# A first token tile in four pieces, products pass by pass, and row roots applied after the banks are emptied

**Trace summary.** One profiled execution on the slowest core, in us unless ns is written; L12 is line 12 of the kernel. 1 busy time (PEld: TensorE's weight loads), 2 busy tenths in 40 slices (PEclk: granted clock), 3 DMA queues, 4 the chain that ended last, 5 costly groups with the idle time before them and its releaser, 6 DMA issues.

```text
span 501.5 us, 6869 instructions; the slowest of 8 cores (499.6 to 501.5 us)
## 1 busy us (share of the span) xinstructions
PE 493.1 (98%) x2522; PEld 407.8 (81%) x2522; DVE 357.1 (71%) x507; ACT 316.1 (63%) x458; POOL 91.6 (18%) x59
## 2 busy tenths in 40 slices
PE   7999999999999999999999999999999999999997
PEld 4998877788888888788788878887887677888885
DVE  3885779795524403728778677679898899999992
ACT  3955896995320133342352568798997679988880
POOL 1000100000004335555322129950000000000000
PEclk9999999999999999999999999999999999999999
DMA  8952566999233212252161249979899999999971
GB/s 230 314 186 105 151 195 175 319 283 308 93 98 102 77 50 65 87 152 81 41 166 47 84 75 286 311 225 308 274 321 291 339 338 284 341 339 320 317 246 42
DMA packets 30659, 101.17 MB, mean 202 GB/s; under 512 B 5649, under 2 KB 6161, under 8 KB 30626
## 3 DMA queue, kind: packets, MB, share of 16 engines
q1 hardware_dynamic: 30626, 100.74, 64.6%
HBM read 99.08 MB, written 0.60 MB: 199 GB/s over the span
## 4 chain that ended last, share of the span: by engine, by line
PE 80%; DVE 9%; ACT 5%; DMA 3%; issue 2%; SPq 1%; DVEq 0%; ACTq 0%
PE bank L303 61%; DMA xt<-xt 3%; PE bank L1640 3%; PE bank L1623 3%; DVE wl L280 2%; DVE xsum L972 1%; PE bank L319 1%; PE bank L1593 1%; ACT wh L268 1%; PE bank L1220 1%; DVE hL L965 1%; ACT ge L799 1%; PE bank L659 1%; PE bank L1597 1%; PE bank L657 1%
## 5 line engine op out<-in xcount | busy, mean ns | idle before, releaser
L280 DVE TENSOR_TENSOR wl<-stage,wh 128x1024 fp32r<-128x1024 f32 (+1 forms) x125 | 148.8, 1228 | 27.7 <-ACT wh L268 27.1
L268 ACT CAST wh<-stage 128x1024 fp32r<-128x1024 f32 (+1 forms) x140 | 142.0, 1045 | 33.0 <-PE bank L303 31.9
L303 PE MATMUL bank<-wh,hH 128*128 128x512 f32 (+3 forms) x272 | 105.7, 388 | 2.3 <-DVE hL L958 0.9
L303 PE MATMUL bank<-wh,hL 128*128 128x512 f32 (+3 forms) x272 | 102.8, 378 | 0.0
L303 PE MATMUL bank<-wl,hH 128*128 128x512 f32 (+3 forms) x272 | 102.5, 377 | 0.0
L280 POOL TENSOR_TENSOR wl<-stage,wh 128x1024 fp32r<-128x1024 f32 x30 | 72.1, 2417 | 29.3 <-ACT wh L268 27.9
L303 PEld LDWEIGHTS bank<-wh,hH 128*128 128x128 f32 x272 | 51.6, 190 | 12.2 <-DVE wl L280 1.9
L303 PEld LDWEIGHTS bank<-wl,hH 128*128 128x128 f32 x272 | 51.6, 190 | 8.8
L303 PEld LDWEIGHTS bank<-wh,hL 128*128 128x128 f32 x272 | 51.7, 190 | 6.6 <-issue 0.2
L303 PE MATMUL bank<-hH,wh 128*128 128x512 f32 x128 | 51.3, 401 | 0.0
L303 PE MATMUL bank<-hH,wl 128*128 128x512 f32 x128 | 50.0, 391 | 0.0
(11 more groups left out here) (340 smaller groups left out, 847.8 us busy)
## 6 DMA issues: line engine op xcount, KB each, us to landing
stage<-w_up SPq DMA_DIRECT2D x32, 512.0 KB, 18.1
stage<-w_down SPq DMA_DIRECT2D x32, 512.0 KB, 19.1
stage<-w_mg SPq DMA_DIRECT2D x24, 512.0 KB, 8.0
stage<-w_gv SPq DMA_DIRECT2D x8, 512.0 KB, 17.9
stage<-w_gk SPq DMA_DIRECT2D x8, 512.0 KB, 6.1
stage<-w_sk SPq DMA_DIRECT2D x8, 512.0 KB, 3.7
stage<-w_sv SPq DMA_DIRECT2D x8, 512.0 KB, 3.6
table<-bias_rev SPq DMA_DIRECT2D x8, 512.0 KB, 5.6
```

Source lines behind the costliest of these rows:

```text
L268: ins = eng.copy(dst, src)
L280: eng.tensor_tensor(WL[x_.part][:, :, 0:n], staged(x_), WH[x_.part][:, :, 0:n].bitcast(F32), ALU.subtract).then_inc(w_low[x_.part], 1)
L303: last = pe.matmul(dst, lhs, rhs, start=(j == 0 and n == 0), stop=(j == g.nslots - 1 and n == 5))
```

**Starting point.**

| | before |
|---|---|
| median of three runs, us | 502.92 |
| profiled execution, us | 503.26 |
| span of the profiled core (core 7, slowest of 8), us | 501.5 |
| spans of the eight cores, us | 499.6 to 501.5 |
| TensorE (PE) busy | 493.1 us, 98% |
| weight loads (PEld) busy | 407.8 us, 81% |
| VectorE (DVE) busy | 357.1 us, 71% |
| ScalarE (ACT) busy | 316.1 us, 63% |
| GpSimd (POOL) busy | 91.6 us, 18% |
| chain that ended last, by engine | PE 80%, DVE 9%, ACT 5%, DMA 3%, issue 2% |
| mean granted TensorE clock, cores 0 to 7 | 1.000 0.996 0.999 1.000 1.000 0.996 1.000 0.997 |

**Task.**

```python
def _rms(x, g):
    return x * lax.rsqrt(jnp.mean(x * x, axis=-1, keepdims=True) + RMS_EPS) * g

h = _rms(x, ln_mix_g[l])                 # 1024 tokens x 1024
proj = h @ w_in[l]
(gq, gk, gv, ga, gr, sq, sk, sv, nq, nkc, nvc, nks, nvs, nkw, nvw, ngate, mgate) = jnp.split(proj, ...)
log_a = log_sigmoid(ga @ w_a2 + b_a) / 16          # in _gla
ks = _rms(ks, k_g); kw = _rms(kw, k_g)             # in _nsa, over 64 columns
k_cmp = compress(nkc, ...); v_cmp = compress(nvc, ...)
```

**Patch.**

1. The first k-tile of tokens and the weights of slot 0 are one input `first`, loaded in four pieces: gains, weights of k-tile 0 and token tiles 0 and 1; token tiles 2 and 3; token tiles 4 to 7; weights of k-tile 1. The second token k-tile comes in two halves. High and low parts are formed piece by piece.
2. In slots 0, 1 and 2 the products run by passes (high by high over the token tiles, then the weights' low part, then the tokens' low part), each pass waiting only for what it reads. Slot 3 stays tile by tile.
3. The square sums go to bank 4, after that bank has been emptied: four token tiles ahead of the last unit of slot 3, four after the first unit of GV.
4. Banks are emptied unscaled. VectorE then multiplies the roots into the gate columns (128x128) and `kcn` (128x1024), and GpSimd into the key and value columns of `kv`, ahead of its copies for the bucket table. VectorE subtracts `lowT` and splits slot 6 ahead of the squares of the keys; the branch gate takes its root in the sigmoid's scale. 9 idle products replace 12.

```diff
-            IDLE_PRODUCTS = 12
+            IDLE_PRODUCTS = 9
@@ SyncE
-                sp.dma_start(first_in[:, 0:KT + FIRST], w["first_half"]).then_inc(first_tokens_in, 16)
-                sp.dma_start(first_in[:, KT + FIRST:KT + 2 * FIRST], w["second_half"]).then_inc(w_loaded[slots[0].stage], 16)
-                column_tiles(1, 2)
+                for n, (a, b) in enumerate(FIRST_GROUPS):
+                    cols = slice(FIRST_TOKENS + a * P if n else 0, FIRST_TOKENS + b * P)
+                    sp.dma_start(first_in[:, cols], w["first"][:, cols]).then_inc(first_in_sems[n], 16)
+                cols = slice(FIRST_TOKENS + S, FIRST_TOKENS + S + KVA.ncols)
+                sp.dma_start(first_in[:, cols], w["first"][:, cols]).then_inc(w_loaded[slots[0].stage], 16)
+                sp.dma_start(xt[1][:, 0:HALF], w["xt"][P:2 * P, 0:HALF]).then_inc(xt_in[1], 16)
+                sp.dma_start(xt[1][:, HALF:S], w["xt"][P:2 * P, HALF:S]).then_inc(second_half_in, 16)
@@ GpSimd
+                pool.wait_ge(scaled, 2)
+                both = kv[:, :, KV_KS:KV_GA]
+                pool.tensor_tensor(both, both, with_dim(r_key, 2, 2 * ND), ALU.mult).then_inc(kv_scaled, 1)
+                both = kv[:, WT0:NT, KV_KW:KV_NG]
+                pool.tensor_tensor(both, both, with_dim(r_key[:, WT0:NT], 2, 2 * ND), ALU.mult).then_inc(kv_scaled, 1)
@@ TensorE
-                pe.wait_ge(first_low, 1)
-                for i in range(NT):
-                    pe.wait_ge(x_low, 1 + i // 4)
-                    product_unit(pe, KVA, 0, i, hH, hL, (0,))
+                pe.wait_ge(first_high, 1)
+                pe.wait_ge(x_high, 1)
+                one_pass(0, 0, (0, 2), WH, hH)
+                pe.wait_ge(x_high, 2)
+                one_pass(0, 0, (2, 4), WH, hH)
+                pe.wait_ge(first_low, 1)
+                one_pass(0, 0, (0, 4), WL, hH)
...
+                for j in (1, 2):
+                    x_ = slots[j]
+                    for k in range(2):
+                        pe.wait_ge(w_high[x_.part], x_.split)
+                        pe.wait_ge(x_high, 2 * j + k + 4)
+                        one_pass(j, k, (0, NT), WH, hH)
+                        pe.wait_ge(w_low[x_.part], x_.split)
+                        one_pass(j, k, (0, NT), WL, hH)
+                        pe.wait_ge(x_low, 2 * j + k + 4)
+                        last = one_pass(j, k, (0, NT), WH, hL)
+                    last.then_inc(w_used, 1)
+                pe.wait_ge(x_low, KT + 3)
+                for i in range(NT):
+                    if i == NT - 1:
+                        square_sums(0)
+                    product_unit(pe, KVA, 3, i, hH, hL)
+                for i in range(4):
+                    product_unit(pe, GV[0], 0, i, hH, hL)
+                    if i == 0:
+                        square_sums(1)
                 for t in range(ACT_TILES, NT):
                     wait_emptied(pe, KVA, t)
+                pe.wait_ge(scaled, 1)
                 for i in range(2):
                     gates_low_turned(i)
+                pe.wait_ge(scaled, 2)
@@ ScalarE
-                roots.guess(act)
-                act.wait_ge(r_ok, 2)
                 for t in range(ACT_TILES):
-                    act.activation(kcn[:, t, :], b[:, 0:CMP_W], ACT.Copy, scale=r_key[:, t:t + 1])
+                    act.copy(kcn[:, t, :], b[:, 0:CMP_W])
...
                 high(act, 5)
+                roots.guess(act)
@@ VectorE
                 low(dve, 4)
-                dve.wait_ge(ss_full, 1)
+                for t in range(ACT_TILES, NT):
+                    b = wait_bank(dve, KVA, t)
+                    n = kv_width(t)
+                    dve.tensor_copy(kcn[:, t, :], b[:, 0:CMP_W])
+                    empties(dve.tensor_copy(kv[:, t, 0:n], b[:, CMP_W:CMP_W + n]), KVA, t)
+                low(dve, 5)
+                dve.wait_ge(ss_full, 2)
                 roots.mean_square(dve)
                 roots.refine(dve)
...
+                ga = kv[:, :, KV_GA:KV_KW]
+                dve.tensor_tensor(ga, ga, with_dim(r_key, 2, RANK), ALU.mult).then_inc(scaled, 1)
+                dve.tensor_tensor(kcn[:, :, :], kcn[:, :, :], with_dim(r_key, 2, CMP_W), ALU.mult).then_inc(scaled, 1)
```

More of the change, by code:

```diff
@@ L499, in project_keys_values_decays @@
         def project_keys_values_decays(block):
-            FIRST = HALF + KVA.ncols
-            first_in = at("first_in", X + 66, [P, KT + 2 * FIRST])
+            ACT_TILES = NT // 2
+            FIRST_TOKENS = KT + KVA.ncols
+            FIRST_GROUPS = ((0, 2), (2, 4), (4, NT))
+            first_in = at("first_in", X + 66, [P, FIRST_TOKENS + S + KVA.ncols])
             gT = first_in[:, 0:KT]
-            first_halves = first_in[:, KT:KT + 2 * FIRST].rearrange("p (h n) -> p h n", h=2)
-            first_tokens, first_weights = first_halves[:, :, 0:HALF], first_halves[:, :, HALF:FIRST]
+            first_tokens = first_in[:, FIRST_TOKENS:FIRST_TOKENS + S]
+            first_weights = (first_in[:, KT:FIRST_TOKENS], first_in[:, FIRST_TOKENS + S:FIRST_TOKENS + S + KVA.ncols])
             xt = [None] + [at(f"xt{k}", X + 4 * k, [P, S]) for k in range(1, KT)]
@@ L510, in project_keys_values_decays @@
             const_in, gains_in = sem("const_in"), sem("gains_in")
-            first_tokens_in, first_high, first_low = (sem("first_" + n) for n in ("tokens", "high", "low"))
+            first_in_sems = [sem(f"first_in{i}") for i in range(len(FIRST_GROUPS))]
+            second_half_in = xt_in[0]
+            first_high, first_low = (sem("first_" + n) for n in ("high", "low"))
             one_ok, x_high, x_low, sq_done, sq_added, ss_full, r_ok = (
                 sem("n1_" + n) for n in ("one", "high", "low", "square", "added", "sums", "root"))
-            SS = bank[NT - 1][:, 512 - NT:512]
+            SUMS_BANK = ACT_TILES
+            SS = bank[SUMS_BANK][:, 512 - NT:512]
             roots = Roots("n1r", SS, stat[:, 1, 0:NT], r_key, stat[:, 3, 0:NT], D)
@@ L535, in project_keys_values_decays @@
                 sem("b_" + n) for n in ("abs", "min", "exp", "ln", "cum", "end", "biases", "eplus", "eminus", "rsig"))
-            kv_act, kv_dve, kcv_ok, ksq, zeros, wa2_ok, lowT_high, sr_ok = (
-                sem("b_" + n) for n in ("kv_act", "kv_dve", "kcv", "ksq", "zeros", "wa2", "lowT_high", "sr"))
+            kv_scaled, scaled, kcv_ok, ksq, zeros, wa2_ok, lowT_high, sr_ok = (
+                sem("b_" + n) for n in ("kv_scaled", "scaled", "kcv", "ksq", "zeros", "wa2", "lowT_high", "sr"))
             kroots = Roots("b_kr", *stat_rows(4, 0, NT + NWT), ND)
@@ L552, in project_keys_values_decays @@
             splits = list(block_slots("kv", None, SPLITS_AHEAD))
-            ACT_TILES = NT // 2
-            IDLE_PRODUCTS = 12
+            IDLE_PRODUCTS = 9
             def rel_cols(n):
@@ L686, in _ @@
                 for _ in range(IDLE_PRODUCTS):
-                    pe.matmul(bank[NT - 1][:, :], zerob[:, :], with_dim(zerob[:, :], 1, 4), start=True, stop=True)
-                pe.wait_ge(first_low, 1)
-                for i in range(NT):
-                    pe.wait_ge(x_low, 1 + i // 4)
-                    product_unit(pe, KVA, 0, i, hH, hL, (0,))
-                pe.wait_ge(x_low, 3)
-                for i in range(NT):
-                    product_unit(pe, KVA, 0, i, hH, hL, (1,))
-                second = slots[1]
@@ L696, in _ @@
[L696 to L705, removed]
+                    pe.matmul(bank[SUMS_BANK][:, :], zerob[:, :], with_dim(zerob[:, :], 1, 4), start=True, stop=True)
@@ new lines, in one_pass @@
+                def one_pass(j, kk, token_tiles, wt, xt_):
+                    part = slots[KVA.slot[j]].part
+                    for i in range(*token_tiles):
+                        t, cols = KVA.where[i]
+                        last = pe.matmul(bank[KVA.banks[i]][:, 0:cols], xt_[:, t, 2 * j + kk, :], wt[part][:, kk, 0:cols],
+                                         start=(j == 0 and kk == 0 and wt is WH and xt_ is hH), stop=False)
+                    return last
+                first = slots[0]
@@ new lines, in _ @@
+                pe.wait_ge(first_high, 1)
[3 more added lines that the diff above has]
+                one_pass(0, 0, (2, 4), WH, hH)
+                pe.wait_ge(first_low, 1)
+                one_pass(0, 0, (0, 4), WL, hH)
+                pe.wait_ge(x_high, 3)
+                one_pass(0, 0, (4, NT), WH, hH)
+                pe.wait_ge(x_low, 2)
+                one_pass(0, 0, (0, 4), WH, hL)
+                one_pass(0, 0, (4, NT), WL, hH)
@@ new lines, in _ @@
+                pe.wait_ge(x_low, 3)
+                one_pass(0, 0, (4, NT), WH, hL)
+                for half in range(2):
+                    token_tiles = (4 * half, 4 * half + 4)
+                    pe.wait_ge(w_high[first.part], first.split)
+                    pe.wait_ge(x_high, 4 + half)
+                    one_pass(0, 1, token_tiles, WH, hH)
+                    pe.wait_ge(w_low[first.part], first.split)
```

(99 more changed lines are left out.)

**Effect.** Run time stayed within half a per cent, up by 0.26%.

The kernel became slightly slower: 504.09 us against 502.74 us for the kernel before (medians of ten runs each), a ratio of 1.0026 with a 95% interval of 1.0016 to 1.0035. Forecast were 500.4 us and a gain.

What follows compares the result with a forecast made beforehand. TensorE, busy 98% of the span, was taken as the bound, so only its idle time and low clock could be won: 502.9 - 2.4 (start) - 0.1 (clock) = 500.4 us, 8 in 10 between 498.9 and 502.3.

Steps and rivals of the forecast that it cites:

- The lead: Start of the kernel: third k-tile starts at 13.45 us instead of 15.9, so TensorE is 2.4 us ahead.
- Downstream everything follows TensorE and shifts along.: After the roots and scaling: all later work moves earlier with TensorE, so the 2.4 us stays in the total.
- up to the fourth slot: Slots at the start: no later data wait seen that takes the 2.4 us away, as far as the fourth slot.
- The first product at 5.0 us: Start: smaller first pieces let the first real product begin at about 5.0 us, against 6.49 before.
- The second k-tile: Start: with half of the second token tile there, its products begin at about 9.3 us instead of 11.94.
- the third: Third k-tile at the start: its token cast starts at 12.29 and takes 1.15, so products start at 13.45 us.
- as much elsewhere: Start: new short gaps may cost as much as halving the square-sum block saves; 0.1 us counted as gain.
- Square sums in halves: Square sums, two halves of about 0.96 us: may save most of core 7's 1.7 us low-clock cost; 0.1 us counted.
- Roots and scaling: Ahead of the turns of gates and keys: they end at 43.6 us, 0.9 us before TensorE asks.
- the rival: Ahead of the turns: late roots outweigh the lead, TensorE idles and loses clock, 504.0 us; slower by over 0.2%: 0.08.

**Why the prediction was wrong.**

**What decided it.** The lead was real and was given back, and that is the step that failed: "Downstream everything follows TensorE and shifts along." A transfer does not. Slot 7, the last weights of the first GV product, waits behind the one-hot rows of the bucket table, 97 packets that one DMA engine moves one after the other in about 18 us. ScalarE casts slot 7 before it forms the gate values, so it waited up to 3.8 us for it, and TensorE then waited up to 2.4 us for banks of GV. With that load alone spread over the engines (96 rows and 1), the change took 501.84 us and a ratio of 0.9991 to the kernel before, instead of 504.09 us and 1.0026; the same edit left the kernel before at 0.9997. Even so the interval of 0.9991 (0.9974 to 1.0007) holds 1: the forecast gain of 2.4 us would not have come without the tail either, since the lead was 1.4 us and the late roots took 0.3 to 0.4 us of it. The prediction had seen no data wait "up to the fourth slot" and looked at none behind it. The sign was in the kernel before: a DMA share of 0.07 from 42 to 50 us on core 0, and one core that waited 0.8 us for the same weights.

**Why slower, and not the same.** Taken over all cores and runs the change averages 500.2 us, about the 500.0 of the kernel before, run beside the experiments; its slowest core averages 502.1 against 500.9 us. The loss is in the spread. Core spans with a mean clock of 0.997 or less are 25 of 72 in the change, 17 of 96 with the load spread, 22 of 176 in the kernel before. One kind comes from the wait ahead of GV (core 2: 1.7 us idle, then clock 0.60 over 4 us), the other from the start (core 6: 1.6 us idle, then 0.57). As shares the counts are 35%, 18% and 12.5%; so about three quarters of the excess over the kernel before go with the load, an estimate from small counts.

**The lead at the start.** Forecast 2.4 us, measured about 1.4 us at the gates on cores that kept their clock. The first product at 5.0 us was right (4.7 to 5.4). The second k-tile was put at 9.3 and came at 9.6 to 11.0 on these cores, at 12.97 on core 6; the third at 13.45 and came at 14.5 to 15.0. The mis-sized term is the arrival of the pieces, for which the prediction gave times and no rate: between 5 and 8 us they drew 142 to 213 GB/s, against 197 to 249 on the cores before. The price of the gaps, which I had put at "as much elsewhere", was right in kind: two of eight cores lost clock there, as did two before.

**Square sums in halves.** The block of eight sums (16 records of one column) had been followed by a clock of 0.58 on one core, and the forecast was that halving it would save most of that. In halves of 0.95 us none of eight cores lost clock there. What did it is open: the sums also moved to a later place, where TensorE no longer waits for the adds. With the earlier start kept and square sums, roots and scaling put back, it waited 0.8 to 2.0 us for the adds on seven cores, six lost clock behind the whole block, and the kernel took 505.37 us, 1.0051.

**Roots and scaling.** The forecast put their end at 43.6 us, 0.9 us before TensorE asks. On core 4, which kept its clock, the scaling ended at 44.8 us and the turns that read it began at 46.4; on core 6 it was 46.7 and 48.3. TensorE did not wait. So the rival, roots that come late, did not happen; that its price, 504.0 us, is almost the measured time is chance. What the forecast left out is 0.3 us: the guess of the keys' roots moved into ScalarE's chain of gate values, and the wait ahead of GV appears on all cores when only the late square sums, roots and scaling are put into the kernel before. That part by itself measured 1.0004 (0.9992 to 1.0016), and 0.4 us on cores at full clock.

**What to carry to other kernels.**

Before counting a lead through a fully busy engine, list what does not move with it: transfers in flight, and the other engines' instructions that stand in program order in front of the ones that feed it. Look for a DMA share of about one sixteenth that lasts: here it was a load of 97 rows, a prime number, and the weights asked for behind it were cast 1.6 to 2.5 us after its last packet. And where the metric is the slowest of eight cores, a mean that stays the same with a wider spread is a loss.

**What the runs showed of the hardware.**

- A transfer of 97 rows of 4,608 bytes ran packet by packet, 0.174 us each (about 26 GB/s), over 17.5 to 18.7 us, with a DMA share of 0.07, one engine of sixteen; as 96 rows and 1 row its packets were through by 35 to 40 us instead of 49 to 52, and the share at 46 us was 0.00.
- An idle stretch of 1.6 us (core 6, at 7 us) was followed by a granted clock of 0.57 over four microseconds, while 2.4 us on core 0 (at 66 us) lost next to nothing. With the one-hot load spread, waits of 2.6 and 2.9 us at the same place of the start (cores 4 and 6) were followed by the full clock, 1.00. The levels are 1.2 and 2.4 GHz. The Trainium skill, "TensorE: Matmul & The Clock Gate", section "Part 1: The HAM clock gate (the "warmup" mystery)", gives half rate as the state of an idle array and lets recent activity lift it. The direction agrees; that longer gaps cost nothing shows that the gap's length alone does not decide.
- The eight square sums in one block, behind a wait of 0.8 to 2.0 us on seven cores, were followed by half clock on six of them; in one block without such a wait on one core of eight (kernel before); in two blocks of four, with full products between and no wait, on none.
